# Second normalization of a transformer trunk: transposing through a scaled diagonal instead of scaling first

**Profile.** How to read it: one execution, slowest core, us unless ns; L and a number is a source line. 1 busy time by engine, 2 the same in 40 slices (tenths; PEclk the granted TensorE clock), 3 DMA queues, 4 the chain that set the end, 5 groups by cost and what they waited for, 6 DMA issues and landing times. The chain is left out here.

```text
span 1068.7 us, 11864 instructions
## 1 busy us (share of the span) xinstructions
PE 1001.8 (94%) x4498; PEld 488.0 (46%) x4533; DVE 449.3 (42%) x957; ACT 214.1 (20%) x407; POOL 54.5 (5%) x71
## 2 busy tenths in 40 slices
PE   3999999999999999899999999999999999999992
PEld 1757644475555545663333333333433433433440
DVE  0101442282111114363554554554555545545666
ACT  2101200111000003322222222222222222222222
POOL 1100000000000000001000000000000000000000
PEclk9799999999999999999999999999999999999995
DMA  9982066630635152516999999999999999999921
GB/s 336 380 302 79 1 236 237 238 108 1 235 127 208 39 202 93 197 34 271 420 420 419 419 418 416 413 420 416 415 412 416 399 412 412 412 416 397 368 98 59
DMA packets 66585, 301.89 MB, mean 282 GB/s; under 512 B 7020, under 2 KB 7180, under 8 KB 39392
## 3 DMA queue, kind: packets, MB, share of 16 engines
q1 hardware_dynamic: 59376, 281.51, 66.3%
q0 software_dynamic: 7152, 19.61, 4.9%
HBM read 303.88 MB, written 3.80 MB: 288 GB/s over the span
## 5 line engine op out<-in xcount | busy, mean ns | idle before, releaser
L951 PE MATMUL bank<-ring,QK 128*64 128x512 f32 x1024 | 225.2, 592 | 0.8 <-issue 0.8
L951 PEld LDWEIGHTS bank<-ring,QK 128*64 128x64 f32 x1024 | 73.9, 137 | 146.8 <-issue 146.8
L980 PE MATMUL bank<-Fm,VG 128*128 128x512 bf16 x544 | 123.1, 379 | 11.7 <-issue 8.0
L1723 DVE TENSOR_TENSOR hT<-bank,hT 128x512 f32<-128x512 f32 x210 | 130.4, 685 | 6.5 <-PE bank L1024 5.1
L651 PE MATMUL bank<-hT,ring 128*128 128x384 f32 x384 | 128.6, 492 | 4.7 <-DVE QK L1506 3.7
L973 PE MATMUL bank<-ring,VG 128*64 128x512 f32 x512 | 116.9, 598 | 0.5 <-ACT VG L1265 0.5
L651 PEld LDWEIGHTS bank<-hT,ring 128*128 128x128 f32 x384 | 73.5, 192 | 56.7 <-DVE QK L1506 3.9
L980 PEld LDWEIGHTS bank<-Fm,VG 128*128 128x128 bf16 x576 | 53.8, 97 | 71.4 <-issue 6.4
L691 PE MATMUL bank<-ring,hT 128*128 128x512 f32 x192 | 83.4, 594 | 0.0
L1732 DVE TENSOR_TENSOR Fm<-bank,Fm 128x512 f32<-128x512 f32 x64 | 44.3, 693 | 90.1 <-ACT Fm L1272 90.1
L1272 ACT CAST Fm<-bank 128x512 bf16<-128x512 f32 x64 | 37.4, 585 | 214.7 <-PE bank L973 214.7
(11 more groups left out here) (327 smaller groups left out, 842.4 us busy)
## 6 DMA issues: line engine op xcount, KB each, us to landing
ring<-in_w_exp_gate SPq DMA_DIRECT2D x69, 1024.0 KB, 9.0
ring<-in_w_exp_up SPq DMA_DIRECT2D x69, 1024.0 KB, 11.6
ring<-in_w_exp_down SPq DMA_DIRECT2D x69, 1024.0 KB, 10.0
ring<-in_w_ada SPq DMA_DIRECT2D x12, 2048.0 KB, 13.6
ring<-in_w_in SPq DMA_DIRECT2D x10, 2048.0 KB, 12.8
ring<-in_w_four_out SPq DMA_DIRECT2D x2, 2048.0 KB, 16.5
ring<-in_w_out SPq DMA_DIRECT2D x2, 2048.0 KB, 8.2
ring<-in_w_ret_out SPq DMA_DIRECT2D x1, 2048.0 KB, 11.9
```

The costliest lines, as they stand in the source:

```text
L951: ins = mm(ps[0][n * SLOTS:(n + 1) * SLOTS, :], xT[:, k, n * SLOTS:(n + 1) * SLOTS], expert(2 * s + n)[0][:, k, :, :], start=(k == 0), sto ...
L980: ins = mm(ps[4 + g % 4][:, :], slotT[:, k, t * P:(t + 1) * P], y[:, h * 512:(h + 1) * 512], start=(n == 0), stop=(n == 2))
L1723: v.tensor_tensor(into, o, into, ALU.add).then_inc(sem("summed"), 1)
```

**Starting point.**

- median of 3 runs: 1067.58 us (1067.55 to 1070.62)
- the profiled execution's own time: 1070.62 us
- its span in the profile: 1068.7 us
- TensorE busy (PE): 1001.8 us, 94%
- weight loads (PEld): 488.0 us, 46%
- VectorE busy (DVE): 449.3 us, 42%
- ScalarE busy (ACT): 214.1 us, 20%
- DMA: 301.89 MB, mean 282 GB/s

**Reference program.**

```python
def _rmsnorm(x, g):
    xf = x.astype(jnp.float32)
    y = xf * lax.rsqrt(jnp.mean(xf * xf, axis=-1, keepdims=True) + EPS)
    return (y * g.astype(jnp.float32)).astype(x.dtype)

def _trunk_layer(x, cond, ...):
    ...
    x = x + g1 * mix
    h = _rmsnorm(x, norm2_g) * (1.0 + sc2) + sh2
    x = x + g2 * _moe(h, w_router, router_bias, we_g, we_u, we_d, ws_g, ws_u, ws_d)
```

**Patch.** The scaled copies of x are dropped. VectorE scales the identity by r instead, a 128 x 128 diagonal for each tile, and TensorE multiplies strided columns of x (every eighth, as weights) by that diagonal, which transposes and scales at once; the kernel's first normalization has this form already (`turned_1`, L630). ScalarE no longer takes part in the scaling, and the waits for the two buffers of scaled copies go with them.

```diff
--- before.py
+++ after.py
@@ -250,7 +250,7 @@
         gain_in2 = small[:, 272:280]
         scale_in2 = small[:, 280:288]
         shift_in2 = small[:, 288:296]
-        x_turn = [a.rearrange("p (k q) -> p k q", k=KC) for a in (MB[:, :], AB[:, :, :].rearrange("p a b -> p (a b)")[:, 0:D], MB[:, :])]
+        diag_2 = work[:, 512:512 + T].rearrange("p (t q) -> p t q", t=TT)
 
 
 
@@ -782,13 +782,11 @@
                     done(ins)
 
             def turned_2(t):
-                pe.wait_ge(sem("normed2_low"), t + 1)
+                pe.wait_ge(sem("diag2_ready"), t + 1)
                 for half in range(2):
-                    if half:
-                        pe.wait_ge(sem("normed2_high"), t + 1)
                     o = bank(f"h2T{t}{half}")
                     for k in range(4):
-                        ins = nc.tensor.transpose(o[:, k * P:(k + 1) * P], x_turn[t][:, half * 4 + k, :], ident)
+                        ins = mm(o[:, k * P:(k + 1) * P], x[:, t, half * 4 + k::KC], diag_2[:, t, :], start=True, stop=True)
                     done(ins)
 
             def turned_back(t):
@@ -1176,15 +1174,6 @@
                 nc.scalar.activation(junk[2], x[:, t, :], ACT.Square, accum_out=ssq[:, t:t + 1]).then_inc(sem("ssq2"), 1)
                 act.wait_ge(sem("var2"), t + 1)
                 nc.scalar.activation(rstd[:, t:t + 1], rstd[:, t:t + 1], ACT.Sqrt).then_inc(sem("std2"), 1)
-                act.wait_ge(sem("rstd2"), t + 1)
-                if t == 0:
-                    act.wait_ge(sem("states_written"), 32)
-                if t == 1:
-                    act.wait_ge(sem("g2_stored"), 16)
-                if t == 2:
-                    computed(act, "h2T01")
-                src = x[:, t, :].rearrange("p (q k) -> p k q", k=KC)[:, 4:KC, :]
-                nc.scalar.mul(x_turn[t][:, 4:KC, :], src, rstd[:, t:t + 1]).then_inc(sem("normed2_high"), 1)
 
             def turned_2(t):
                 o = tile(f"h2T{t}0")
@@ -1531,16 +1520,8 @@
                 r = rstd[:, t:t + 1]
                 v.tensor_scalar(r, ssq[:, t:t + 1], 1.0 / D, EPS, ALU.mult, ALU.add).then_inc(sem("var2"), 1)
                 dve.wait_ge(sem("std2"), t + 1)
-                v.reciprocal(r, r).then_inc(sem("rstd2"), 1)
-                dve.wait_ge(sem("rstd2"), t + 1)
-                if t == 0:
-                    dve.wait_ge(sem("states_written"), 32)
-                if t == 1:
-                    dve.wait_ge(sem("g2_stored"), 16)
-                if t == 2:
-                    computed(dve, "h2T00")
-                src = x[:, t, :].rearrange("p (q k) -> p k q", k=KC)[:, 0:4, :]
-                v.tensor_scalar(x_turn[t][:, 0:4, :], src, r, None, ALU.mult).then_inc(sem("normed2_low"), 1)
+                link(v.reciprocal(r, r))
+                v.tensor_scalar(diag_2[:, t, :], ident, r, None, ALU.mult).then_inc(sem("diag2_ready"), 1)
 
             def turned_2(t):
                 o = tile(f"h2T{t}1")
```

**Predicted.** TensorE was taken to bound the changed stretch: 3 x 2.9 = 8.7 us added, about 1.2 us back from ScalarE, leaving +7.5 us, plus 1.5 us for the clock, gave 1076.5 us, range 1072 to 1081.

**Outcome.** Run time went up by 0.54%.

The changed kernel takes 1073.53 us at the median (1070.88 to 1078.78, 10 runs) against 1067.57 us (1064.07 to 1071.73, 10 runs): a ratio of 1.0054, 95% interval 1.0031 to 1.0077, or 3.3 to 8.2 us slower. The prediction was 1076.5 us, 1072 to 1081.

The account below looks back on a forecast made before the run.

Parts of the forecast that it names:

- TensorE bounds the stage and the shift is kept to the end: Around the transposes TensorE runs without a gap, waiting 3.35 us only before the logits; later TensorE-bound stages keep the +7.5 us.
- 2.9 us more per tile, read from the same form at the kernel's start: At each tile's transposition, 16 strided loads take 3.9 us in place of 1.04 us transposes, 8.7 us over three tiles.
- "The strided load does" set the pace: In the new multiplications the strided weight load, about 0.244 us each, sets the pace, not the moving side or the clock.
- ScalarE's multiply of the third tile gives back 1.2 us: Before the logits, ScalarE goes straight on to their copies without its 1.22 us multiply: about 1.2 us back.
- 1.5 us for a fall of the clock behind the slow loads: Slow loads might lower the clock, as at line 623, slowing the projections right behind: an estimated 1.5 us added.
- The strongest way to no slowdown: Loads from resident x come 0.13 us apart, 16 in 2.1 us: +1.9 us, 1069.5 us; within 0.3% was given 0.06.

**Why the prediction was right, and where it was not.**

The main cause of the 6 us is TensorE's time for the three transpositions, one for each tile of 128 tokens. As fp32 multiplications with every eighth column of x as weights, they take 3.68, 3.67 and 3.92 us, where the transposes of contiguous blocks took 0.88, 0.88 and 1.25: +8.26 us on the engine that bounds this stage. 2.1 us come back: 1.45 because ScalarE's multiply of the third tile is gone, and 0.65 because of where the clock falls. The stretch around the change, from the first matmul of the first tile's transposition to the first of the routed experts, grows from 69.09 to 75.27 us, by 6.18 us, close to the measured difference of the medians, 5.96 us.

*TensorE bounds the stage and the shift is kept to the end: right.* From the first matmul of the experts to the end both kernels take the same time within 0.4 us.

*2.9 us more per tile, read from the same form at the kernel's start: right,* at 2.80, 2.79 and 2.67 us. That price held because it was read from a row with the same operation, the same stride and the same shape. It came out this close partly by luck: the sixteen loads took 3.68 us and not 3.9, whose 0.244 us per load was read mostly at a clock of 0.50; and the eight transposes came 0.88 us from start to start of the next work, while 1.04 us is the length of their row, which runs on under what follows. The two errors, 0.22 and 0.16 us, nearly cancel.

*"The strided load does" set the pace: right for this form, and too wide as a statement.* Four kernels, each the kernel before with another layout of the scaled tile, with multiplications by the identity in place of its transposes, or with both, part the two things that the change puts together. TensorE's time for the first tile, at full clock (the last figure of the table is the changed kernel's):

| weights | transposes | fp32 multiplications |
|---|---|---|
| contiguous | 0.88 us | 1.78 us |
| every second column (8 bytes) | not tried | 1.88 us |
| every fourth column (16 bytes) | not tried | 3.61 us |
| every eighth column (32 bytes) | 0.87 us | 3.68 us |

With transposes that read every eighth column, the stage was not slower at all (a stretch of 68.66 us against 69.09). With fp32 multiplications of contiguous blocks it grew by 2.8 us, and with every fourth column by 7.5 us (in these three ScalarE's multiply was kept). So of the 2.8 us per tile, 0.9 are the second load and matmul of each multiplication (16 where there were 8), and 1.9 are its loads slowing from 0.111 to 0.23 us each.

The multiplications slow down between 8 and 16 bytes from column to column. The Trainium skill, in Advanced Engine Details and Errata, section SBUF Cachelines, has lines of 16 bytes and asks for at least two accesses to one for full speed; the multiplications agree, 1.88 us with two values in a line and 3.61 with one. No stride between 8 and 16 bytes was run, so that the line is the reason, and not some other limit between the two, is argued and not shown. The Trainium skill, in SBUF — State Buffer, in the note on cachelines under Door 1, counts a stride of 4 fp32 as free; the 3.61 us say otherwise, and the measurement decides. Why the transposes stay at 0.87 us under the same stride is open: their loads last 190 ns and not 335, and nothing here shows what makes the difference.

*ScalarE's multiply of the third tile gives back 1.2 us: right,* 1.45 us measured from the sum of squares to ScalarE's next copy. Those of the first two tiles gave back nothing, as forecast. With the new form for the third tile alone, the kernel took 1068.23 us against 1068.38, and the stretch 69.04 us against 69.09: 1.44 us from ScalarE and 1.27 us from where the clock fell pay for 2.68 us more on TensorE.

*1.5 us for a fall of the clock behind the slow loads: wrong, and the step that failed.* Its sign was wrong too. I took the fall at the kernel's start, where the same loads stood beside matmuls with two moving columns, as a sign that strided loads lower the clock. Behind the first two tiles the granted clock stayed at 1.00 without a break. The one fall of the stage follows TensorE's wait ahead of the router's logits, in both kernels, and lasts about as long in both (439.4 to 442.8 us before, 441.6 to 445.0 us after). In the kernel before most of it lies on the shared expert's matmuls, which slow with it (4.77 us for the first half; with the new form for the third tile alone the fall had all but ended when it began, and it took 3.50 us). In the changed kernel 2.1 of its 3.4 us lie on strided loads, which hardly slow (3.92 us for the third tile against 3.67 for the second), and the first half takes 4.12 us: -0.65 us. The error of 2.15 us on this term is most of the distance between the forecast +9 and the measured +6; the rest is 2.67 instead of 2.9 us on the third tile, smaller differences on the others, and 0.25 us more from ScalarE.

*The strongest way to no slowdown,* loads from the resident x at the transposes' spacing, did not come: the changed kernel's sixteen loads took 3.68 us and not 2.1. Multiplications of contiguous blocks took 1.78 us, so 2.1 us would have been about the price of a layout that the change does not have.

**What to carry to other kernels.**

Folding a scale into a transposition by a diagonal gives each fp32 block two loads and matmuls instead of one, and its weights keep the layout of the resident tensor: where that is a stride of 16 or 32 bytes, as measured here, price it at 0.23 us per load of 128 columns and not at the 0.11 us of contiguous weights, or lay the tensor out so that the wanted values stand at most 8 bytes apart (0.12 us). Look for the engine whose work ends last before each tile; removing ScalarE's multiply paid only at the third tile, the only one that was waited for. Where executions differ by some microseconds ahead of the change, measure it from its first instruction to the next stage's and let the medians confirm the sum.

**What was not expected of the hardware.**

Transposes read every eighth fp32 column at the pace of contiguous ones (0.87 and 0.88 us for eight), while fp32 multiplications from the same stride take twice as long as contiguous ones (3.68 and 1.78 us for sixteen loads). And the slow loads nearly keep their pace at either level of the clock: with every fourth column a tile took 3.61 us at 1.00 and 3.82 us at 0.50, while with every second column it went from 1.88 to 3.52 us, nearly as long as the slow ones at full clock. A fall of the clock that lands on the slow loads is therefore nearly free, which gave 0.65 us back in the changed kernel and 1.27 us where only the third tile was changed.
